# First step of two modulation sums on ScalarE, query rotations two gate units later, in a retention and MLP trunk on eight cores

## The chip, the cores and the metric

The kernel runs on all eight cores of one Trainium2 chip, the same program on each, with other tokens. The cores exchange nothing. The time is the device time of the slowest core in microseconds (us). The engines are called as the profile calls them: PE is TensorE (PEld its weight loads), DVE is VectorE, ACT is ScalarE, POOL is GpSimd, SP is SyncE, which here only issues DMAs.

## The reference, cut to what matters

One layer, batch 1, 1024 tokens, width 1024, 4 heads, everything in float32:

```python
cond = jax.nn.silu(c)
mod = cond @ ada_w[0] + ada_b[0]
sh1, sc1, gt1, sh2, sc2, gt2 = [m[:, None, :] for m in jnp.split(mod, 6, axis=-1)]
h = rms_norm(x, norm_mix_g[0]) * (1.0 + sc1) + sh1
q, k, v, g = jnp.split(h @ ret_w_in[0], [RET_QK, 2 * RET_QK, 2 * RET_QK + RET_V], axis=-1)
q, k = rotate_pairs(q, cos, sin), rotate_pairs(k, cos, sin) * (RET_DK ** -0.5)
o = rms_norm(retention_scan(q, k, v))            # causal, decay per head
x = x + (1.0 + gt1) * ((jax.nn.silu(g) * o) @ ret_w_out[0])
h = rms_norm(x, norm_mlp_g[0]) * (1.0 + sc2) + sh2
x = x + (1.0 + gt2) * (jnp.square(jax.nn.relu(h @ mlp_w1[0])) @ mlp_w2[0])
return rms_norm(x, final_norm_g)
```

The change is about `sc2` and `gt1`, two of the six slices of `mod`, and about the rotation of the queries `q`.

## The kernel before

Each core owns 128 tokens. It makes keys for all 1024 tokens, and queries, gates, outputs and the MLP for its own 128 only. Every matrix comes in as units of 128 x 1024 float32 (512 KB), in one order, `STREAM`, that SP works off: for each unit it waits until the buffer's last content has been used, then issues the DMA. A weight unit is then split in two float32r parts, so that a product is made of three matmuls: ACT writes the high part (`split_hi`, `weights_hi`, line 527), DVE subtracts it for the low part (`split_lo`, `weights_lo`, line 786), and PE waits for both (`wait_split`) and runs `product` (lines 1219 to 1221). `wsplit` has six slots; ACT may begin unit n only when PE has used unit n - 6.

Every engine's order is written out by hand. Units concerned here, in the order of the stream: `W_K23` (units 4 to 7, keys of heads 2 and 3), the eight panels of `sc2`'s matrix, the eight of `gt1`'s and its bias, then `W_Q` (units 8 to 15, Q0 to Q7 below) and `W_G` (units 16 to 31, G0 to G15 below).

- **The sums.** `sc2` and `gt1` are sums over eight panels, each multiplied by a column of `cond` (one number for each partition). The partitions are added up by PE later. `mod_step` does one panel on DVE: panel 0 by a scaled copy (line 928, TENSOR_SCALAR), panels 1 to 7 by multiply and add (line 931, SCALAR_TENSOR_TENSOR), each after the one before. `scale2_steps` fills `sc2_sum`, `gate1_steps` fills `gt1_sum`. Each step also frees a buffer for SP.
- **Key rotations.** `rope(n)` multiplies the keys of one of eight sets out of PSUM by cosine and sine (DVE, lines 955 to 958); POOL subtracts and adds (lines 498, 499). DVE does `rope(3)`, six panels of `sc2`, `rope(4)`, two of `sc2` and four of `gt1`, `rope(5)`, four more and the bias, `rope(6)`, the low parts of Q0 to Q4, `rope(7)`. The last needs the final key matmul of PE.
- **Queries and gates.** PE multiplies Q0 to Q7, then G0 to G3, then `mod_row` (line 1419, adds the partitions of `gt1_sum`), G4 to G7, then turns the rotated queries (line 1446), then G8 to G15. Each `rope_queries(n)` is six DVE instructions (lines 968 to 974) on 128 x 256. DVE does them between low parts: after that of G2 and after that of G3.
- **ACT** makes the high parts of units 4 and 5, copies `h_own` (line 617), then makes those of units 6 and 7 and of the Q and G units. DVE has a queue in order too, so what stands behind a waiting instruction waits as well.

Of the kernel before, what the change touches and what calls it, by code (L numbers as in the profile page):

```python
# [23 lines left out]
ACT = mybir.ActivationFunctionType  # L24
# [23 lines left out]
SH1, SC1, GT1, SH2, SC2, GT2 = range(6)  # L48
# [8 lines left out]
W_K01, W_K23, W_Q, W_G = 0, 4, 8, 16  # L57
# [8 lines left out]
def mod1_units(kt):  # L66
    return [("mod1", kt, i) for i in range(2)]


STREAM = [("xt", tile) for tile in range(TT // 2)] + mod1_units(0) + [("w", W_K01)] + mod1_units(1)  # L70
# [23 lines left out]
STREAM += [("w", w) for w in range(W_MLP, N_WEIGHTS)]  # L94

POS = {unit: p for p, unit in enumerate(STREAM)}

# [18 lines left out]
SLOT, BEFORE, TURN, last_in = [], [], [], {}  # L118
released = {i: POS["w", W_V + 3] + 0.5 for i, (name, _) in enumerate(SLOTS) if name in ("rows0", "rows4")}
for p, unit in enumerate(STREAM):  # L120
    usable = [i for i, (name, _) in enumerate(SLOTS) if POS[SLOT_GROUPS[name][1]] <= p <= POS[SLOT_GROUPS[name][2]]]
    slot = min(usable, key=lambda i: released.get(i, -1))
# [10 lines left out]
def through(unit):  # L133

    return SPLIT_INDEX[unit] + 1


def summed_through(unit):

    return sum(x[0] in ("mod", "bias") and x[1] in (SC2, GT1, SH2, GT2) for x in STREAM[:POS[unit] + 1])  # L140

H_ORDER = [(0, 0), (1, 0), (0, 1), (1, 1)] + [(kt, part) for kt in range(2, KT) for part in range(2)]
# [49 lines left out]
def build(nc, xtok, vec, mod1, mod, bias, weights, gfin, trig_d, trig_own_d, table_d, col_d, eye, out):  # L194
    ctx = ExitStack()
    with ctx:
        def sem(name):
            return ctx.enter_context(nc.semaphore(name))

        def sb(name, shape, dt=F32, into=ctx):  # L200
            return into.enter_context(nc.sbuf_tensor(name, shape, dt))
# [60 lines left out]
        with ExitStack() as c:  # L262
# [4 lines left out]
            gt1_sum = sb("gt1_sum", [P, D], into=c)  # L267
# [10 lines left out]
        sc2_sum = sb("sc2_sum", [P, D])  # L278
# [3 lines left out]
        cond = sb("cond", [P, KT])  # L282
# [28 lines left out]
        h_made, h_hi, h_lo = sem("h_made"), sem("h_hi"), sem("h_lo")  # L311

        cond_cols_done = sem("cond_cols_done")
        mod1_acc, mod1_read, mod1_summed, mod1_gathered, mods1_done = sem("mod1_acc"), sem("mod1_read"), sem("mod1_summed"), sem("mod1_gathered"), sem("mods1_done")
        mod_added = sem("mod_added")
        h_own_done = sem("h_own_done")
        k_done, k_read, roped = sem("k_done"), sem("k_read"), sem("roped")
        q_read, q_roped, qt_done, qt_read = sem("q_read"), sem("q_roped"), sem("qt_done"), sem("qt_read")
# [46 lines left out]
        def half(n):  # L365
            return slice(n * HALF, (n + 1) * HALF)

        def chunk(n):
            return slice(n * P, (n + 1) * P)

        def mod1_panel(kt, k):
            p = POS["mod1", kt, k // 4]
            return staged_unit(p)[:, (k % 4) * 2 * P:(k % 4 + 1) * 2 * P]
# [10 lines left out]
        def squared_through(i):  # L384

            by = SQUARED_BY[i]
            return squared[by], sum(other == by for other in SQUARED_BY[:i + 1])
# [4 lines left out]
        def arrived(p):  # L392
            return staged[SLOT[p]], 16 * (TURN[p] + 1)

        def staged_unit(p):
            name, i = SLOTS[SLOT[p]]
            return slots_in[name][:, i, :]

        def split_part(s, part):
            return wsplit[:, s % SPLIT_SLOTS, part, :]  # L400

        def split_done(unit):
            return split, through(unit)
# [18 lines left out]
        @block.sync  # L422
        def _(sp):
            for p, unit in enumerate(STREAM):
                if unit == ("w", W_Q):
                    sp.wait_ge(mod1_acc, 2 * 3)
                    sp.dma_start(trig_own[:, :, :, :], trig_own_d).then_inc(trig_own_in, 16)
                if unit == ("w", W_K23):
                    sp.wait_ge(xt_turned, 2 * TT)
                    sp.wait_ge(*squared_through(6))  # L430
                    sp.wait_ge(*squared_through(7))
                    sp.dma_start(trig[:, :, :], trig_d).then_inc(trig_in, 16)
                    sp.dma_start(col[:, :, :], col_d).then_inc(trig_in, 16)
                group = SLOTS[SLOT[p]][0]
                free_after = SLOT_GROUPS[group][3]
                if BEFORE[p] is None and free_after:

                    if free_after == "first half":

                        sp.wait_ge(k_done, 5)  # L440
                    else:
                        sp.wait_ge(unit_used, through(free_after))
                    sp.wait_ge(h_own_done, 1)
                elif BEFORE[p] is not None:

                    before = STREAM[BEFORE[p]]
                    if before[0] == "xt":
                        sp.wait_ge(xt_turned, 2 * (before[1] + 1))
                        sp.wait_ge(*squared_through(before[1]))
                    elif before[0] == "mod1":  # L450
                        sp.wait_ge(mod1_acc, 2 * before[1] + before[2] + 1)
                    elif before[0] in ("mod", "bias"):
                        sp.wait_ge(mod_added, summed_through(before))
                    else:
                        sp.wait_ge(*split_done(before))
                if unit[0] == "bias":
                    sp.dma_start(staged_unit(p)[0:1, :], bias[unit[1] // 4:unit[1] // 4 + 1, :]).then_inc(staged[SLOT[p]], 16)
                    continue
                if unit[0] == "mod1":
                    source = mod1[unit[1], unit[2]]  # L460
                elif unit[0] == "mod":
                    source = mod[unit[1] - GT1, unit[2]]
                elif unit[0] in ("x", "xt"):
                    source = xtok[unit[1]]
                else:
                    source = weights[unit[1]]
                sp.dma_start(staged_unit(p), source).then_inc(staged[SLOT[p]], 16)
            sp.wait_ge(out_made[0], 1)
            sp.dma_start(out[:, half(0)], result[:, half(0)]).then_inc(out_stored, 16)
            sp.wait_ge(out_stored, 32)  # L470
# [43 lines left out]
        def _(act):  # L514
            def split_hi(unit):

                s, p = SPLIT_INDEX[unit], POS[unit]
                act.wait_ge(*arrived(p))
# [10 lines left out]
            def first_unit_hi(i):  # L529

                unit = ("w", W_K01)
                act.wait_ge(*arrived(POS[unit]))
                act.activation(split_part(0, 0)[:, half(i)], staged_unit(POS[unit])[:, half(i)], ACT.Copy)\
                    .then_inc((first_hi, hi_made)[i], 1)

            def weights_hi(first, count):
                for w in range(first, first + count):
                    split_hi(("w", w))
# [77 lines left out]
            for x in range(2):  # L616
                last = act.activation(h_own[:, x, :, :], xt[:, 0, x, :, chunk(0)].bitcast(F32), ACT.Copy)
            last.then_inc(h_own_done, 1)
            weights_hi(W_K23 + 2, 2)
            weights_hi(W_Q, 2)  # L620
            weights_hi(W_Q + 2, KT - 2)

# [109 lines left out]
            for j in range(4):  # L732
# [3 lines left out]
                               scale=gains[:, 1, 4 + j:5 + j], bias=shifts[:, 1, 4 + j:5 + j]).then_inc(h2_made[1], 1)  # L736
# [45 lines left out]
        def _(dve):  # L782
# [23 lines left out]
            def weights_lo(first, count):  # L806
                for w in range(first, first + count):
                    split_lo(("w", w))
# [114 lines left out]
            def mod_step(m, k, into):  # L923

                panel = staged_unit(POS["mod", m, k])
                dve.wait_ge(*arrived(POS["mod", m, k]))
                if k == 0:
                    v.tensor_scalar(into, panel, cond[:, 0:1], None, ALU.mult).then_inc(mod_added, 1)
                else:
                    dve.wait_ge(mod_added, summed_through(("mod", m, k - 1)))  # L930
                    v.scalar_tensor_tensor(into, panel, cond[:, k:k + 1], into, ALU.mult, ALU.add).then_inc(mod_added, 1)  # L931

            def bias_step(m, into):

                p = POS["bias", m]
                dve.wait_ge(*arrived(p))
                dve.wait_ge(mod_added, summed_through(("mod", m, KT - 1)))
                v.tensor_tensor(into[0:1, :], into[0:1, :], staged_unit(p)[0:1, :], ALU.add).then_inc(mod_added, 1)
# [35 lines left out]
                v.tensor_tensor(to[:, :, 1, :], to[:, :, 1, :], odd_cos, ALU.add).then_inc(q_roped, 1)  # L974

            def scale2_steps(first, count):
                for k in range(first, first + count):
                    mod_step(SC2, k, sc2_sum[:, :])

            def gate1_steps(first, count):  # L980
                for k in range(first, first + count):
                    mod_step(GT1, k, gt1_sum[:, :])

            rope(0)
# [16 lines left out]
            rope(7)  # L1001
            weights_lo(W_Q + 5, 1)
            weights_lo(W_Q + 6, 2)
            weights_lo(W_G, 3)
            rope_queries(0)
            weights_lo(W_G + 3, 1)
            rope_queries(1)
            weights_lo(W_G + 4, 12)

            def token_unit(i):  # L1010

# [636 lines left out]
```

## Time and profile before

| | us |
|---|---|
| median of 3 runs | 376.0 (375.31 to 376.45) |
| the profiled execution, its own time | 375.64 |
| its span on the slowest core, core 2 | 373.8 |
| spans of the eight cores | 371.3 to 373.8 |

The profile is of core 2. Its span runs from the first to the last instruction; the execution's own time is 1.84 us longer. PE is busy in 356.3 us of the span. A PE matmul's end is modelled and two overlap, so its pace is read from the starts of matmuls that follow each other. Times of rows count from the start of the span.

### The profile page before, as it was taken

The numbers are of one execution on the slowest core, as the hardware profiler recorded it, in microseconds if no ns is written. First come the engines' busy times: TensorE is split into PE (matmuls) and PEld (weight loads), VectorE is DVE, ScalarE is ACT, GpSimd is POOL, SyncE is SP. The second block draws the span as 40 slices with busy tenths as digits, with TensorE's granted clock in tenths as the row PEclk, the third lists the DMA queues.
The fourth block names the chain that finished last, engine by engine and source line by source line (L and its number), as shares of the span: only waits on it lengthen the run. The fifth ranks groups of instructions, "written<-read, shape, count | busy, mean of one in ns | idle before, by whom it ended". The sixth has DMA issues, their size and how long they took to land.

```text
span 373.8 us, 4970 instructions; the slowest of 8 cores (371.3 to 373.8 us)
## 1 busy us (share of the span) xinstructions
PE 356.3 (95%) x1820; PEld 292.9 (78%) x1820; DVE 306.8 (82%) x398; ACT 214.5 (57%) x306; POOL 44.3 (12%) x35
## 2 busy tenths in 40 slices
PE   0999999999999999999999999999999999999993
PEld 0887777888888877899888888788877888888883
DVE  0567675989999999937999599599969998898885
ACT  1666343520013667656722298688479996987942
POOL 0102000085433910000000000120000000000000
PEclk9999999999999999999999999999999999999997
DMA  7999998713669999999799999679999999999911
GB/s 189 326 337 339 335 314 273 258 68 122 181 200 269 331 338 343 338 307 343 203 304 336 324 350 304 228 199 305 336 343 343 316 325 328 354 345 304 313 57 56
DMA packets 29052, 104.52 MB, mean 280 GB/s; under 512 B 3490, under 2 KB 3618, under 8 KB 28900
## 3 DMA queue, kind: packets, MB, share of 16 engines
q1 hardware_dynamic: 28228, 102.54, 84.1%
q0 software_dynamic: 368, 1.31, 1.2%
q10 hardware_dynamic: 432, 0.36, 0.3%
q8 instruction: 14, 0.23, 0.2%
q14 instruction: 10, 0.08, 0.1%
HBM read 103.67 MB, written 0.52 MB: 279 GB/s over the span
## 4 chain that ended last, share of the span: by engine, by line
PE 51%; issue 28%; DVE 16%; DMA 2%; ACT 1%; POOL 1%; POOLq 0%; ACTq 0%; DVEq 0%
PE bank L1219 13%; PE bank L1221 13%; PE bank L1220 12%; DVE wsplit L786 4%; PE bank L1459 4%; DVE sc_sum L931 3%; DVE gt_sum L931 3%; PE bank L1243 3%; DMA vecs<-vec_in 2%; PE bank L1270 2%; DVE krot L956 1%; PE bank L1470 1%; DVE scratch L958 1%; PE bank L1259 1%; DVE scratch L957 1%
## 5 line engine op out<-in xcount | busy, mean ns | idle before, releaser
L527 ACT ACTIVATE wsplit<-stage 128x1024 fp32r<-128x1024 f32 x51 | 52.8, 1060 | 60.5 <-DMA stage<-weights_in 40.4
L786 DVE TENSOR_TENSOR wsplit<-stage,wsplit 128x1024 fp32r<-128x1024 f32 x51 | 63.2, 1268 | 8.6 <-ACT wsplit L527 8.3
L1219 PE MATMUL bank<-xt,wsplit 128*128 128x512 f32 x128 | 51.4, 401 | 0.8 <-DVE xt L857 0.8
L1221 PE MATMUL bank<-xt,wsplit 128*128 128x512 f32 x128 | 49.9, 390 | 0.0
L1220 PE MATMUL bank<-xt,wsplit 128*128 128x512 f32 x128 | 49.9, 390 | 0.0
L786 DVE TENSOR_TENSOR wsplit<-mlp_stage,wsplit 128x1024 fp32r<-128x1024 f32 x31 | 35.9, 1218 | 0.8 <-ACT wsplit L527 0.8
L527 ACT ACTIVATE wsplit<-mlp_stage 128x1024 fp32r<-128x1024 f32 x31 | 31.3, 1057 | 2.2 <-PE bank L1221 2.1
L1219 PEld LDWEIGHTS bank<-xt,wsplit 128*128 128x128 f32 x128 | 24.0, 188 | 7.6 <-issue 1.8
L1221 PEld LDWEIGHTS bank<-xt,wsplit 128*128 128x128 f32 x128 | 24.0, 188 | 5.2
L786 DVE TENSOR_TENSOR wsplit<-rows_stage,wsplit 128x1024 fp32r<-128x1024 f32 x23 | 27.2, 1220 | 0.7 <-ACT wsplit L527 0.2
L1220 PEld LDWEIGHTS bank<-xt,wsplit 128*128 128x128 f32 x128 | 24.1, 188 | 4.4
L498 POOL TENSOR_TENSOR krot<-krot,scratch 128x512 f32<-128x512 f32 x8 | 19.3, 2417 | 66.1 <-DVE scratch L958 66.0
L1219 PE MATMUL bank<-wsplit,h2t 128*128 128x512 f32 x64 | 25.5, 398 | 0.3 <-DVE wsplit L786 0.3
L1219 PE MATMUL bank<-wsplit,hid_t 128*128 128x512 f32 (+1 forms) x68 | 25.7, 378 | 0.0
L1221 PE MATMUL bank<-wsplit,hid_t 128*128 128x512 f32 (+1 forms) x68 | 25.6, 377 | 0.0
L1220 PE MATMUL bank<-wsplit,hid_t 128*128 128x512 f32 (+1 forms) x68 | 25.6, 377 | 0.0
L1221 PE MATMUL bank<-wsplit,h2t 128*128 128x512 f32 x64 | 25.0, 390 | 0.0
L1220 PE MATMUL bank<-wsplit,h2t 128*128 128x512 f32 x64 | 24.9, 389 | 0.0
L527 ACT ACTIVATE wsplit<-rows_stage 128x1024 fp32r<-128x1024 f32 x23 | 23.6, 1063 | 2.2 <-PE bank L1221 2.1
L1221 PE MATMUL bank<-sc,wsplit 128*128 128x512 f32 x64 | 24.9, 389 | 0.0
L1220 PE MATMUL bank<-sc,wsplit 128*128 128x512 f32 x64 | 24.9, 389 | 0.0
L1219 PE MATMUL bank<-sc,wsplit 128*128 128x512 f32 x64 | 24.9, 389 | 0.0
(204 smaller groups left out, 760.2 us busy)
## 6 DMA issues: line engine op xcount, KB each, us to landing
stage<-weights_in SPq DMA_DIRECT2D x51, 512.0 KB, 11.3
mlp_stage<-weights_in SPq DMA_DIRECT2D x31, 512.0 KB, 18.1
stage<-mod_in SPq DMA_DIRECT2D x23, 512.0 KB, 11.6
rows_stage<-weights_in SPq DMA_DIRECT2D x23, 512.0 KB, 16.8
keys_stage<-mod_in SPq DMA_DIRECT2D x11, 512.0 KB, 14.2
zt_stage<-weights_in SPq DMA_DIRECT2D x11, 512.0 KB, 10.6
stage<-xtok_in SPq DMA_DIRECT2D x7, 512.0 KB, 13.9
x_stage<-weights_in SPq DMA_DIRECT2D x6, 512.0 KB, 9.1
```

The source lines that it names most:

```text
L498: pool.tensor_tensor(k_even, k_even, odd_sin, ALU.subtract)
L527: act.activation(split_part(s, 0), staged_unit(p), ACT.Copy).then_inc(hi_made, 1)
L786: return v.tensor_tensor(into, value, high.bitcast(F32), ALU.subtract)
L931: v.scalar_tensor_tensor(into, panel, cond[:, k:k + 1], into, ALU.mult, ALU.add).then_inc(mod_added, 1)
L956: v.tensor_tensor(k_odd, even, sin, ALU.mult)
L957: v.tensor_tensor(odd_sin, odd, sin, ALU.mult)
L1219: mm(into, stationary(0), moving(0), start=start, stop=False)
L1220: mm(into, stationary(0), moving(1), start=False, stop=False)
L1221: return mm(into, stationary(1), moving(0), start=False, stop=stop)
L1243: last = nc.tensor.transpose(bank[XT_BANKS[j]][:, chunk(a)], staged_unit(POS["xt", i])[:, chunk(4 * n + a)], ident[:, :])
L1270: last = mm(mod1_sum(kt)[g * QUAD:(g + 1) * QUAD, :], cond_cols[:, GROUPS * i + g, :], mod1_panel(kt, GROUPS * i + g), start=i == 0, stop= ...
L1459: last = mm(bank[SCORE_BANKS[n]][:, chunk(i)], krot[:, h, a, chunk(4 * b + i)], qt[:, 2 * h + a, :], start=a == 0, stop=a == 1)
```

## The change

ACT now makes panel 0 of `sc2_sum` and panel 0 of `gt1_sum`, as a copy with a scale (`mod_begin`). The first stands behind the copies of `h_own` and ahead of the high part of unit 6; the second behind that of unit 7, and it waits for `h_lo` too, since `gt1_sum` lies where `norms` lay. A new semaphore, `mod_begun`, tells of both. DVE's panel 1 waits for it, and so does SP where a buffer last held one of these two panels; `mod_added` no longer counts them. On DVE, `rope_queries(0)` now follows the low part of G4 in place of G2, and `rope_queries(1)` that of G6 in place of G3.

```diff
+BEGUN = [("mod", SC2, 0), ("mod", GT1, 0)]
 def summed_through(unit):
-    return sum(x[0] in ("mod", "bias") and x[1] in (SC2, GT1, SH2, GT2) for x in STREAM[:POS[unit] + 1])
+    return sum(x[0] in ("mod", "bias") and x not in BEGUN for x in STREAM[:POS[unit] + 1])
...
+                    elif before in BEGUN:
+                        sp.wait_ge(mod_begun, BEGUN.index(before) + 1)
...
+            def mod_begin(m, into):
+
+                act.wait_ge(*arrived(POS["mod", m, 0]))
+                act.activation(into, staged_unit(POS["mod", m, 0]), ACT.Copy, scale=cond[:, 0:1]).then_inc(mod_begun, 1)
+
+            mod_begin(SC2, sc2_sum[:, :])
             weights_hi(W_K23 + 2, 2)
+            act.wait_ge(h_lo, len(H_ORDER))
+            mod_begin(GT1, gt1_sum[:, :])
             weights_hi(W_Q, 2)
...
-                    dve.wait_ge(mod_added, summed_through(("mod", m, k - 1)))
+                    if ("mod", m, k - 1) in BEGUN:
+                        dve.wait_ge(mod_begun, BEGUN.index(("mod", m, k - 1)) + 1)
+                    else:
+                        dve.wait_ge(mod_added, summed_through(("mod", m, k - 1)))
...
             def scale2_steps(first, count):
-                for k in range(first, first + count):
+                for k in range(max(first, 1), first + count):
...
             def gate1_steps(first, count):
-                for k in range(first, first + count):
+                for k in range(max(first, 1), first + count):
...
-            weights_lo(W_G, 3)
+            weights_lo(W_G, 5)
             rope_queries(0)
-            weights_lo(W_G + 3, 1)
+            weights_lo(W_G + 5, 2)
             rope_queries(1)
-            weights_lo(W_G + 4, 12)
+            weights_lo(W_G + 7, 9)
```

DVE's order around the query rotations. Lines 786 and 798 are the low parts (those of `x_stage` are G4 and G5, of `z_stage` G6 and G7), lines 968 to 974 and 983 to 989 one `rope_queries`. Before:

```order
103 L786 TENSOR_TENSOR wsplit<-stage,wsplit 128x1024 x5
104 L968 TENSOR_TENSOR qrot<-bank,trig_own 128x2x128
105 L969 TENSOR_TENSOR qrot<-bank,trig_own 128x2x128
106 L970 TENSOR_TENSOR gate<-bank,trig_own 128x256
107 L971 TENSOR_TENSOR gate<-bank,trig_own 128x256
108 L973 TENSOR_TENSOR qrot<-qrot,gate 128x2x128
109 L974 TENSOR_TENSOR qrot<-qrot,gate 128x2x128
110 L786 TENSOR_TENSOR wsplit<-stage,wsplit 128x1024
111 L968 TENSOR_TENSOR qrot<-bank,trig_own 128x2x128
```

And with the change, the same place of DVE's order:

```order
101 L798 TENSOR_TENSOR wsplit<-stage,wsplit 128x1024 x6
102 L798 TENSOR_TENSOR wsplit<-x_stage,wsplit 128x1024
103 L983 TENSOR_TENSOR qrot<-bank,trig_own 128x2x128
104 L984 TENSOR_TENSOR qrot<-bank,trig_own 128x2x128
105 L985 TENSOR_TENSOR gate<-bank,trig_own 128x256
106 L986 TENSOR_TENSOR gate<-bank,trig_own 128x256
107 L988 TENSOR_TENSOR qrot<-qrot,gate 128x2x128
108 L989 TENSOR_TENSOR qrot<-qrot,gate 128x2x128
109 L798 TENSOR_TENSOR wsplit<-x_stage,wsplit 128x1024
110 L798 TENSOR_TENSOR wsplit<-z_stage,wsplit 128x1024
111 L983 TENSOR_TENSOR qrot<-bank,trig_own 128x2x128
```

The low parts of G3 and G4 now stand ahead of the first rotation, and those of G5 and G6 between the two; the last of the gates before the query transposes on PE, G7, follows the second.

ACT's order around the copies of `h_own` (line 617 before, 620 after). Lines 527 and 530 are high parts. Before:

```order
36 L527 ACTIVATE wsplit<-stage 128x1024 x2
37 L617 ACTIVATE h_own<-xt 128x1024 x2
38 L527 ACTIVATE wsplit<-stage 128x1024 x4
39 L527 ACTIVATE wsplit<-zt_stage 128x1024 x4
40 L527 ACTIVATE wsplit<-stage 128x1024 x6
```

With the change:

```order
36 L530 ACTIVATE wsplit<-stage 128x1024 x2
37 L620 ACTIVATE h_own<-xt 128x1024 x2
38 L626 ACTIVATE sc_sum<-stage,cond 128x1024
39 L530 ACTIVATE wsplit<-stage 128x1024 x2
40 L626 ACTIVATE gt_sum<-stage,cond 128x1024
41 L530 ACTIVATE wsplit<-stage 128x1024 x2
```

Line 626 is the new scaled copy: one ahead of the high parts of units 6 and 7, one behind them and ahead of Q0.

## Rows read from the trace of the kernel before

**Rows 1.** The page's part 1: busy us (share of the span) x instructions.

```profile
PE 356.3 (95%) x1820; PEld 292.9 (78%) x1820; DVE 306.8 (82%) x398; ACT 214.5 (57%) x306; POOL 44.3 (12%) x35
```

**Rows 2.** Waits of PE from 44 us on: us in total, times, longest us.

```profile
PE bank L1219 <- DVE wsplit L786: 1.2, 2, 0.9
```

**Rows 3.** Stretches: us, busy us (instructions) of PE, clock, DMA share, GB/s.

```profile
120.00:139.00 19.00, 19.00 (x85) 1.00 1.00 329
139.00:142.00 3.00, 2.10 (x9) 1.00 1.01 343
142.00:175.00 33.00, 33.00 (x213) 1.00 1.00 332
```

**Rows 4.** Timeline of PE: start us, us, operation, count, [idle before <-releaser].

```profile
137.71 0.39 PE L1219 MATMUL bank<-wsplit,h_own 128*128 128x512 f32 x1
...
138.84 0.39 PE L1221 MATMUL bank<-wsplit,h_own 128*128 128x512 f32 x1
140.13 0.50 PE L1219 MATMUL bank<-wsplit,h_own 128*128 128x512 f32 x1 [0.90 <-DVE wsplit L786]
...
141.63 1.88 PE L1419 MATMUL bank<-gt_sum,ones 128*128 128x512 f32 x4
...
147.60 0.39 PE L1219 MATMUL bank<-wsplit,h_own 128*128 128x512 f32 x1
...
148.97 1.03 PE L1446 MATMUL bank<-ident,qrot 128*128 128x128 f32 x8
```

**Rows 5.** Timeline of PE on core 6, the same matmul.

```profile
139.08 0.50 PE L1219 MATMUL bank<-wsplit,h_own 128*128 128x512 f32 x1 [0.94 <-DVE wsplit L786]
```

**Rows 6.** Timeline of DVE, 85 to 126 us; the first sc_sum and gt_sum rows are panel 0.

```profile
85.28 0.74 DVE L928 TENSOR_SCALAR sc_sum<-stage,cond 128x1024 f32<-128x1024 f32 x1
86.12 7.13 DVE L931 SCALAR_TENSOR_TENSOR sc_sum<-keys_stage,cond,sc_sum 128x1024 f32<-128x1024 f32 x4
...
98.46 2.12 DVE L931 SCALAR_TENSOR_TENSOR sc_sum<-stage,cond,sc_sum 128x1024 f32<-128x1024 f32 x1
100.51 1.77 DVE L928 TENSOR_SCALAR gt_sum<-stage,cond 128x1024 f32<-128x1024 f32 x1
102.39 1.28 DVE L931 SCALAR_TENSOR_TENSOR gt_sum<-stage,cond,gt_sum 128x1024 f32<-128x1024 f32 x1
...
124.20 1.21 DVE L786 TENSOR_TENSOR wsplit<-zt_stage,wsplit 128x1024 fp32r<-128x1024 f32 x1
125.33 0.67 DVE L955 TENSOR_TENSOR krot<-bank,trig 128x512 f32<-128x512 f32 x1
```

**Rows 7.** Timeline of DVE, 128 to 147 us: low parts of Q6, G3, G7, and a query rotation's start.

```profile
128.86 2.32 DVE L786 TENSOR_TENSOR wsplit<-stage,wsplit 128x1024 fp32r<-128x1024 f32 x1
...
136.74 0.41 DVE L968 TENSOR_TENSOR qrot<-bank,trig_own 128x256 f32<-128x256 f32 x1
...
138.86 1.22 DVE L786 TENSOR_TENSOR wsplit<-stage,wsplit 128x1024 fp32r<-128x1024 f32 x1
...
145.52 1.22 DVE L786 TENSOR_TENSOR wsplit<-z_stage,wsplit 128x1024 fp32r<-128x1024 f32 x1
```

**Rows 8.** Timeline of ACT: high parts of units 6, Q0, Q5, G7; a scaled copy (L525).

```profile
76.74 1.06 ACT L527 ACTIVATE wsplit<-stage 128x1024 fp32r<-128x1024 f32 x1 [4.88 <-PE bank L1221]
...
110.79 1.06 ACT L527 ACTIVATE wsplit<-stage 128x1024 fp32r<-128x1024 f32 x1 [31.63 <-DMA stage<-weights_in]
...
124.34 1.06 ACT L527 ACTIVATE wsplit<-zt_stage 128x1024 fp32r<-128x1024 f32 x1 [1.66 <-PE bank L1221]
...
140.11 1.06 ACT L527 ACTIVATE wsplit<-z_stage 128x1024 fp32r<-128x1024 f32 x1 [0.81 <-DMA z_stage<-weights_in]
...
154.47 1.15 ACT L525 ACTIVATE wsplit<-stage,rcol 128x1024 fp32r<-128x1024 f32 x1
```

**Rows 9.** Timeline of POOL: parts of the key rotations 4, 6 and 7.

```profile
99.46 2.27 POOL L499 TENSOR_TENSOR krot<-krot,scratch 128x512 f32<-128x512 f32 x1
...
119.81 6.76 POOL L498 TENSOR_TENSOR krot<-krot,scratch 128x512 f32<-128x512 f32 x1 [6.26 <-DVE scratch L958]
126.54 1.29 POOL L499 TENSOR_TENSOR krot<-krot,scratch 128x512 f32<-128x512 f32 x1
...
128.59 1.50 POOL L498 TENSOR_TENSOR krot<-krot,scratch 128x512 f32<-128x512 f32 x1
```

**Rows 10.** DMA issues in 48.9 to 49.2 us, panel 0 of sc2: KB, us to landing.

```profile
stage<-mod_in SPq DMA_DIRECT2D x1, 512.0 KB, 14.4
```

**Rows 11.** DMA issues in 79.3 to 79.8 us, panel 0 of gt1: KB, us to landing.

```profile
stage<-mod_in SPq DMA_DIRECT2D x1, 512.0 KB, 3.5
```

More of the change, by code:

```diff
@@ L314, in build @@
         mod1_acc, mod1_read, mod1_summed, mod1_gathered, mods1_done = sem("mod1_acc"), sem("mod1_read"), sem("mod1_summed"), sem("mod1_gathered"), sem("mods1_done")
-        mod_added = sem("mod_added")
+        mod_added, mod_begun = sem("mod_added"), sem("mod_begun")
         h_own_done = sem("h_own_done")
```

## The prediction

> **What bounds the kernel now.** I read the page's busy shares first [rows 1], then PE's waits [rows 2], then stretches [rows 3], then single instructions. PE is busy in 356.3 of 373.8 us. The reader should look for whether PE ever stops, since a stop is all that other engines can give back. Behind 44 us it waits twice, 1.2 us together, both times for a low part from DVE [rows 2]; around the change the stretches 120 to 139 and 142 to 175 have no idle PE time and that from 139 to 142 has 0.9 us [rows 3]. The stop is at G3. The last unit before it begins at 137.71 and ends with the matmul of 138.84, so a matmul takes (138.84 - 137.71) / 5 = 0.226 us. G3 would begin at 139.07; it begins at 140.13, released by the low part that ran from 138.86 to 140.08 [rows 4, 7]. Two units of six matmuls from 137.71 would bring `mod_row` to 140.42; it starts at 141.63 [rows 4]. The stop costs 1.2 us, with the slower first matmul (0.50 us) in it. It isn't a quirk of core 2: on core 6 the same matmul shows 0.94 us of idle time [rows 5]. Whatever this change can bring, it brings there, and 1.2 us is the ceiling: 0.32%.
>
> **The rotations moved behind G4 and G6.** In DVE's queue one rotation stands between the low parts of G2 and G3 and takes 138.86 - 136.74 = 2.12 us [rows 7]. Moved away, G3's low part starts at 136.74 and is done by 137.96, 1.1 us ahead of PE's 139.07. So this part alone ends the stop at G3. What is late next is G7: the second rotation, 2.12 us, still stands ahead of its low part, and that part ends where it did, at 145.52 + 1.22 = 146.74 [rows 7]. PE, 1.2 us earlier, wants G7 at 147.60 - 1.20 = 146.40 [rows 4]. Alone, this part would give back 0.34 us there and win 0.86 us.
>
> **The two first panels, taken off DVE.** For `sc2` DVE loses the step from 85.28 to 86.12, 0.84 us with the gap behind it [rows 6]. For `gt1` it loses the one from 100.51 to 102.39, 1.88 us, but not all of it: that step was long (1.77 us against 0.74) because POOL's subtraction and addition of rotation 4 ran from 99.46 to 101.73 [rows 6, 9]. POOL's work stays, and the next step will meet it. A step that meets it takes 2.12 us, one that doesn't 1.28 [rows 6], so 0.84 us come back: 1.88 - 0.84 = 1.04 us are won. Together 1.88 us. The bounds are 1.04 us (a further step meets POOL after rotation 3 as well) and 2.72 us (POOL's turn costs nothing); I take 1.88, since the same two POOL operations stand behind each rotation.
>
> **Where that gain ends.** Rotation 6 and the low parts of Q0 to Q4 all come 1.88 us earlier if their high parts do; Q0's high part waits for a DMA [rows 8] whose buffer DVE's sums free, so it comes earlier with them. Q4's low part would end at 125.33 - 1.88 = 123.45. But rotation 7 needs PE's last key matmul, and PE doesn't move here. ACT's high part of Q5 starts at 124.34, released by that same matmul [rows 8]. Rotation 7 so starts at 124.3 in place of 125.33 [rows 6], and only 1.03 us of the 1.88 reach the gates. That is why the uncertainty of the step before counts little: from 1.04 us on, the result is the same.
>
> **The new course, added up.** The queue position behind G2 moves from 136.74 to 135.71. From there, with 1.13 us from one low part to the next (125.33 - 124.20, [rows 6]): G3 at 135.71, G4 at 136.84, first rotation 137.97 to 140.09, G5 and G6 to 142.35, second rotation to 144.47, G7 from 144.47 to 145.69. PE wants G3 at 139.07 and G7 at 146.40: 2.1 us and 0.7 us to spare. Its query transposes, 148.97 - 1.20 = 147.77 [rows 4], want the rotations of 144.47. G7's high part ends at 141.17 [rows 8] and isn't late either. Behind G7, DVE is 146.74 - 145.69 = 1.05 us earlier and PE 1.2; the rows to 175 us show no PE wait that DVE could have caused [rows 3], and what follows is paced by PE, so I carry the 1.2 us to the end.
>
> **What is added.** ACT gets two scaled copies. The nearest row is 1.15 us [rows 8]. The first is covered by the 4.88 us that ACT waits for PE ahead of unit 6's high part; its panel was issued at 48.9 us and landed 14.4 us later, at 63.3 [rows 8, 10], so it doesn't wait. If that cover were gone, 1.15 us would go onto unit 6 and with it onto PE. The second lies in the 31.63 us ahead of Q0; its panel, issued at 79.5, lands at 82.9 [rows 8, 11], 18 us before DVE wants the sum. Queued behind its wait is only Q0, not due before 110. SP waits for these two copies where it waited for DVE; both come earlier than DVE's, and it issues the same DMAs in the same order. POOL's queue isn't touched. Cost: zero, at most 1.15 us.
>
> By engine time the exchange looks bad: 0.74 us on DVE becomes 1.15 on ACT [rows 6, 8]. The Trainium skill, Perfetto Trace Analysis, Optimizing Scalar/DVE Operations, says that DVE is the faster one where it has a performance mode, and that the move may pay all the same if DVE is saturated. If ACT were the bound, two such moves would cost 2 x 0.41 = 0.8 us by these rows and the time would be 376.8; the 4.88 and 31.63 us of idle ACT decide for the trace.
>
> **Sum.** 375.64 (the profiled execution) - 1.2 = 374.4. That execution lies 0.36 us under the median of the runs, 376.0, so the median should be 374.8, and the span of core 2 372.6. A change of 0.3%, 1.13 us, is about what a measurement of this kernel can tell from none, and 1.2 us lies almost on it.
>
> **Rivals.**
> *G7 is late.* POOL's rotation 6 met DVE's run of Q0 to Q4 and waited it out: its subtraction took 6.76 us where an unhindered operation takes 1.29, and the low parts kept 1.2 us [rows 6, 9]. In rotation 7 it went the other way: Q6's low part took 2.32 us while POOL's operation took 1.50 [rows 7, 9]. If rotation 6 now takes turns too, two low parts cost 1.1 us more each; Q4 ends at 123.45 + 2.2 = 125.65, rotation 7 starts 1.35 us later than above and G7's low part ends at 147.04, 0.64 us late. Net gain 0.56: 375.4. For it: starts on DVE shift against POOL's. Against: Q0's low part still follows rotation 6 directly, so POOL's request should fall on the same place in it.
> The Trainium skill, SBUF — State Buffer, section SBUF: two separate sides, has the port that both share as an exclusive lock for one whole instruction, taken by whoever starts first. By that rule POOL gets in after one low part and 375.4 would be the answer; the 6.76 us speak against it for this place.
> *Slower.* The same contest, lost more often. G7's low part makes PE lose more than 1.2 us once it ends behind 146.40 + 1.2 = 147.60, that is once rotation 7 starts behind 124.3 + (147.60 - 145.69) = 126.2. From 123.45 that is 2.8 us, three further turns at 1.1: two at rotation 6 and one in the sums. Then rotation 7 starts at 126.75, G7 ends at 148.14, PE waits 1.74, net +0.5: 376.5. Nothing in the trace shows three.
> *It does nothing.* The stop at G3 moves to another unit at full size, for instance a landing that comes as late as before: 376.0. Against: of G7, the last to land of these, the high part is done at 141.17, 5.2 us ahead of PE's 146.40 [rows 8].
> *More than 1.2.* Only if PE's second wait, 1.2 - 0.9 = 0.3 us [rows 2], goes too: 374.5. It lies in the MLP's start, paced by PE; little speaks for it.
>
> **Chances.** Full gain 0.75, more 0.04, G7 late 0.10, nothing 0.06, slower 0.05. The forecast of 374.8 lies 0.07 us beyond the bound of 0.3%, so the full gain counts a little over half as faster (0.42) and the rest as same (0.33). Faster 0.42 + 0.04 + 0.02 of the late G7 = 0.48; same 0.33 + 0.08 + 0.06 + part of the slower case, 0.02 = 0.49; slower 0.03. Range: 374.8 with 0.9 us below it (the runs of before spread over 1.1 us) and up to 375.9, which takes in the late G7.
>
> **What would show it.** In the changed profile PE's matmul of G3 follows the last of G2 after 0.23 us, and PE waits once behind 44 us, not twice. DVE has two TENSOR_SCALAR rows of panels less there, idles some 0.8 us before rotation 7, and that rotation starts about 124.3. The two ACT copies take 1.15 us, the first inside the wait before unit 6, whose start stays. G7's low part ends 0.7 us before its matmul. Wrong would be: a PE wait at G3 or G7, a late unit 6, or low parts of Q0 to Q4 at 2.3 us.

## The result: 374.39 us after 376.0, and the profile after

| | before | changed |
|---|---|---|
| median, us | 376.0 (375.31 to 376.45) | 374.39 (lowest 374.13) |
| ratio | | 0.9961, 95% interval 0.9947 to 0.9975 |
| profiled execution, own time, us | 375.64 | 374.5 |
| span of its slowest core, us | 373.8 (core 2) | 372.7 (core 1) |

The interval means 0.9 to 2.0 us less. One of the five runs of the changed kernel, at 390.25, had cores 0 and 1 at a lower clock over the whole span and is left out of the ratio; in four experiments below (rotations alone, copies alone, order alone, the table's DMA) and the kernel before beside them, times stand near 396 us for the same reason, so their courses, a measure explained next, are those of cores 2, 3, 6 and 7, which kept the full clock.

Spans of single cores differ by 2.5 us in one execution, since they begin differently: before the change the last key matmul starts at 121.26 us on core 5 and at 123.85 on core 2. So I also give **PE's course**, from the start of the last key matmul (the last one that reads `xt`) to the end of PE's last matmul. On core 2 before that is 367.58 - 123.85 = 243.73 us. The eight cores give 243.73 to 243.84 before and 242.44 to 242.51 after: 1.3 us less on each of them. These are the two ends on core 1 of the changed kernel, from the timeline of PE (start us, us, operation):

```profile
124.00 0.39 PE L1236 MATMUL bank<-xt,wsplit 128*128 128x512 f32 x1
...
366.19 0.28 PE L1236 MATMUL bank<-wsplit,hid_t 128*128 128x256 f32 x1
```

366.47 - 124.00 = 242.47. The waits of PE from 44 us on and the stretches that answer to [rows 2, 3]:

```profile
PE bank L1234 <- DVE wsplit L798: 0.3, 1, 0.3
```

```profile
120.00:139.00 19.00, 19.00 (x86) 15.73 (x85) 18.84 (x18) 12.71 (x13) 11.25 (x5) 1.00 0.98 335
139.00:142.00 3.00, 3.00 (x13) 2.00 (x11) 2.96 (x7) 0.14 (x1) 0.00 (x0) 1.00 1.02 340
142.00:175.00 33.00, 33.00 (x215) 29.52 (x214) 24.37 (x51) 22.68 (x50) 0.00 (x0) 1.00 0.99 331
```

Behind the length of a stretch stand PE, PEld, DVE, ACT and POOL in this order. PE's idle time between 139 and 142 us is gone, and one wait is left, in the MLP. The matmuls that answer to [rows 4]: the last of G2 begins at 138.96 and G3's first at 139.18, 0.22 us later and with no wait; `mod_row` (now line 1434) and G7 follow.

```profile
138.96 0.39 PE L1236 MATMUL bank<-wsplit,h_own 128*128 128x512 f32 x1
139.18 0.39 PE L1234 MATMUL bank<-wsplit,h_own 128*128 128x512 f32 x1
...
140.55 1.88 PE L1434 MATMUL bank<-gt_sum,ones 128*128 128x512 f32 x4
...
146.39 0.42 PE L1234 MATMUL bank<-wsplit,h_own 128*128 128x512 f32 x1
```

DVE, answering to [rows 6, 7]: the first step of each sum is gone; then come the low part of Q4, the start of rotation 7 (line 970), and the low parts of Q6 and G7.

```profile
85.42 7.13 DVE L946 SCALAR_TENSOR_TENSOR sc_sum<-keys_stage,cond,sc_sum 128x1024 f32<-128x1024 f32 x4
...
99.80 2.31 DVE L946 SCALAR_TENSOR_TENSOR gt_sum<-stage,cond,gt_sum 128x1024 f32<-128x1024 f32 x1
...
122.86 2.08 DVE L798 TENSOR_TENSOR wsplit<-zt_stage,wsplit 128x1024 fp32r<-128x1024 f32 x1 [0.16 <-ACT wsplit L530]
124.86 0.68 DVE L970 TENSOR_TENSOR krot<-bank,trig 128x512 f32<-128x512 f32 x1
...
128.39 2.31 DVE L798 TENSOR_TENSOR wsplit<-stage,wsplit 128x1024 fp32r<-128x1024 f32 x1
...
145.03 1.22 DVE L798 TENSOR_TENSOR wsplit<-z_stage,wsplit 128x1024 fp32r<-128x1024 f32 x1
```

G7's low part ends at 146.25 and its matmul starts at 146.39, 0.14 us later (0.10 to 0.14 on the eight cores). That is nearly no room: where PE did wait, at G3 before, it started 0.05 us behind the low part's end, so 0.05 to 0.1 us is left. The rows of ACT [rows 8] and of POOL [rows 9] now:

```profile
71.91 1.14 ACT L626 ACTIVATE sc_sum<-stage,cond 128x1024 f32<-128x1024 f32 x1
76.88 1.06 ACT L530 ACTIVATE wsplit<-stage 128x1024 fp32r<-128x1024 f32 x1 [3.84 <-PE bank L1236]
...
83.22 1.15 ACT L626 ACTIVATE gt_sum<-stage,cond 128x1024 f32<-128x1024 f32 x1 [3.92 <-DMA stage<-mod_in]
...
121.76 1.06 ACT L530 ACTIVATE wsplit<-zt_stage 128x1024 fp32r<-128x1024 f32 x1 [1.66 <-PE bank L1236]
```

```profile
118.24 5.62 POOL L501 TENSOR_TENSOR krot<-krot,scratch 128x512 f32<-128x512 f32 x1 [6.26 <-DVE scratch L973]
```

The first copy took what ACT waited ahead of unit 6 from 4.88 to 3.84 us. The high part of Q4 starts at 121.76, released by PE, and ends 0.04 us before its low part starts: DVE has a gap of 0.16 us there, and in it POOL's operation, waiting since 118.24, gets its turn.

### The profile page after: what moved, and what is told of

It is laid out like the page before. It is cut to its first block, busy times and chain, and to the rows that moved or that the text cites. A ratio compares the mean times of both kernels' runs of the same rounds, so it can differ in the third digit from the quotient of the medians.

```text
span 372.7 us, 4971 instructions; the slowest of 8 cores (370.1 to 372.7 us)
## 1 busy us (share of the span) xinstructions
PE 356.2 (96%) x1820; PEld 293.3 (79%) x1820; DVE 306.2 (82%) x396; ACT 216.4 (58%) x308; POOL 45.4 (12%) x35
## 4 chain that ended last, share of the span: by engine, by line
PE 68%; issue 26%; DMA 2%; DVE 1%; ACT 1%; POOL 1%; POOLq 0%; ACTq 0%; DVEq 0%
PE bank L1234 19%; PE bank L1236 18%; PE bank L1235 18%; PE bank L1474 4%; PE bank L1258 3%; DMA vecs<-vec_in 2%; PE bank L1285 2%; PE bank L1485 1%; PE bank L1274 1%; PE bank L1527 1%; PE bank L1268 1%; PE bank L1434 0%; PE bank L1439 0%; POOL o_sq L481 0%; PE bank L1294 0%
```

## The experiments

Each was run beside the kernel before on the same chip.

### Each part alone

The rotations alone, on the kernel before:

```diff
-            weights_lo(W_G, 3)
+            weights_lo(W_G, 5)
             rope_queries(0)
-            weights_lo(W_G + 3, 1)
+            weights_lo(W_G + 5, 2)
             rope_queries(1)
-            weights_lo(W_G + 4, 12)
+            weights_lo(W_G + 7, 9)
```

> The kernel before with the query rotations moved behind G4 and G6, and nothing given to ACT. The measure is PE's course from the start of its last key matmul to the end of its last matmul: 243.8 us before, 242.5 us with the whole change, within 0.1 us on every core. Theory A (the gain is the stop at G3, and G7 is next): G3's stop goes, but G7's low part ends where it did before, at 146.74 in the times of before, where PE wants G7 at 146.2, so PE waits about 0.5 us at G7: 243.1, and the time is 0.7 us under the kernel before. Theory B (the rotations' place alone decides, G7 has room): 242.5, 1.3 us under before. Theory C (the copies on ACT bring the gain, the place is indifferent): 243.8, no gain.

Measured: course 243.06 to 243.11, 0.7 us under before; ratio 0.9994 (0.9964 to 1.0023), which alone could not tell it from no change. The low part of G7 on core 3 and the matmul behind it:

```profile
145.83 1.22 DVE L786 TENSOR_TENSOR wsplit<-z_stage,wsplit 128x1024 fp32r<-128x1024 f32 x1
```

```profile
146.33 0.39 PE L1221 MATMUL bank<-wsplit,h_own 128*128 128x512 f32 x1
147.10 0.50 PE L1219 MATMUL bank<-wsplit,h_own 128*128 128x512 f32 x1 [0.39 <-DVE wsplit L786]
```

The stop has moved from G3 to G7, and is smaller. Theory A's 243.1 holds; B and C fall. The other half, the changed kernel with the rotations back at their old places:

```diff
-            weights_lo(W_G, 5)
+            weights_lo(W_G, 3)
             rope_queries(0)
-            weights_lo(W_G + 5, 2)
+            weights_lo(W_G + 3, 1)
             rope_queries(1)
-            weights_lo(W_G + 7, 9)
+            weights_lo(W_G + 4, 12)
```

> The changed kernel with the query rotations back behind G2 and G3; ACT keeps its two copies. In the changed kernel rotation 7 came 0.6 us earlier against PE's last key matmul. Theory A (PE follows DVE at G3 and G4 for as long as DVE is late): both low parts come 0.6 us earlier, the stop at G3 shrinks to about 0.4 us, and G4's low part, behind the second rotation, then ends later than PE wants it: 243.2, 0.6 us under before. Theory C (the copies bring all of it): 242.5, 1.3 us under before. Theory B (the rotations' place alone decides): 243.8, no gain.

Measured: course 243.09 to 243.24, 0.6 us under before; ratio 0.9971 (0.9950 to 0.9993). On core 6 the stop at G3 is still there, with 0.33 us of idle time:

```profile
138.71 0.50 PE L1234 MATMUL bank<-wsplit,h_own 128*128 128x512 f32 x1 [0.33 <-DVE wsplit L798]
```

Each part alone brings about half of the 1.3 us, and the two add up to it.

### The order alone, one unit later

On the kernel before, the second rotation behind G7:

```diff
-            weights_lo(W_G, 3)
+            weights_lo(W_G, 5)
             rope_queries(0)
-            weights_lo(W_G + 3, 1)
+            weights_lo(W_G + 5, 3)
             rope_queries(1)
-            weights_lo(W_G + 4, 12)
+            weights_lo(W_G + 8, 8)
```

> The kernel before with the first query rotation behind G4 and the second behind G7, no copies on ACT. Theory A (only the order in DVE's queue counts, since PE wants the rotations no earlier than its transposes behind G7): G3 and G7 are in time, the second rotation ends 0.9 us ahead of the transposes, and PE's course is 242.5, 1.3 us under before, without any work taken off DVE. Rival D (the transposes become the late step, since DVE's work ends no earlier than before): 243.0 or more.

Measured: course 242.37 to 242.49; ratio 0.9959 (0.9939 to 0.9979). PE's waits on core 3:

```profile
PE bank L1219 <- DVE wsplit L786: 0.3, 1, 0.3
```

This is the whole gain of the change without the copies on ACT; the one wait left is the one in the MLP. G7's low part ends 20.75 us behind the start of the last key matmul, 1.5 us earlier than in the changed kernel, and the transposes still find both rotations done. With the second rotation ahead of G7 the copies are worth 0.6 us; with it behind G7 PE waits for nothing there that they could shorten. (The copies together with this order were not run.)

### How much room G7 has

The changed kernel with two more multiplications on DVE behind rotation 7:

```diff
...
             rope(7)
+            for n in range(2):
+                dve.wait_ge(padded, n)
+                v.tensor_tensor(gt2_sum[:, :], trig[:, 0, :], trig[:, 1, :], ALU.mult).then_inc(padded, 1)
             weights_lo(W_Q + 5, 1)
...
+            dve.wait_ge(padded, 2)
             token_unit(0)
```

> The changed kernel with two further multiplications of 128 x 1024 on DVE behind rotation 7, ahead of Q5's low part; their result is overwritten before it is used. It tests the point from which DVE's lateness makes the change a loss. In the changed kernel G7's low part ends 22.27 us behind the start of the last key matmul; in the kernel with the rotations alone it ended at 22.89, and PE's course was longer by the same 0.62 us. Theory A (G7 has no room left, PE follows DVE one for one): the two steps cost 2.4 to 2.6 us, the course is 242.5 + 2.5 = 245.0, which is 1.2 us over the kernel before. Rival (G7 has the 0.7 us of room that the prediction gave it): 244.3, 0.5 us over.

Measured: ratio 1.0051 (1.0035 to 1.0068), 377.56 us. On cores 2, 3 and 4 G7's low part ends 2.25 us later than in the changed kernel and the course is 244.73 to 244.80, 2.3 us longer: one for one, as theory A has it. But most of it isn't lost at G7: the stop itself now falls at Q5, whose low part stands right behind the two steps, and `mod_row` already starts 2.1 us later. At G7 PE waits once more, its matmul starting 0.05 us behind the low part's end, and the rest is lost there. On the other five cores the course is 246.1. This is core 5: timeline of PE, then PE's stretches (us, busy us, clock, DMA share, GB/s).

```profile
132.83 0.50 PE L1238 MATMUL bank<-wsplit,h_own 128*128 128x512 f32 x1 [1.79 <-DVE wsplit L798]
133.17 0.40 PE L1239 MATMUL bank<-wsplit,h_own 128*128 128x512 f32 x1
...
135.38 0.63 PE L1240 MATMUL bank<-wsplit,h_own 128*128 128x512 f32 x1
135.80 0.63 PE L1238 MATMUL bank<-wsplit,h_own 128*128 128x512 f32 x1
```

```profile
120.00:132.00 12.00, 11.05 (x49) 1.00 1.02 327
132.00:136.00 4.00, 3.17 (x10) 0.76 0.98 336
136.00:138.00 2.00, 2.00 (x8) 0.62 1.08 350
138.00:200.00 62.00, 62.00 (x340) 1.00 0.89 292
```

Behind the stop of 1.8 us the matmuls come 0.42 us apart for a while, at the lower of the two clock levels, where 0.227 us is the pace. That costs these cores a further 1.4 us, and the slowest core is one of them.

### The cover of the first copy

The changed kernel with the first scaled copy made eight times:

```diff
...
+            act.wait_ge(*arrived(POS["mod", SC2, 0]))
+            for n in range(7):
+                act.wait_ge(padded, n)
+                act.activation(sc2_sum[:, :], staged_unit(POS["mod", SC2, 0]), ACT.Copy, scale=cond[:, 0:1]).then_inc(padded, 1)
+            act.wait_ge(padded, 7)
             mod_begin(SC2, sc2_sum[:, :])
```

> The changed kernel with the first scaled copy on ACT made eight times, one behind the other, in place of once. ACT waited 3.8 us for PE behind the one copy; seven more, at 1.1 to 1.3 us each, make the high part of unit 6 about 4.5 us late. The prediction's text had the cost of a lost cover go onto unit 6 and with it onto PE: PE would then wait inside the key matmuls. Theory G (unit 6 has room on PE, 6 us, and DVE's queue has none): no wait inside the key matmuls, all of DVE's chain is some 4 us later, and PE loses that behind the last key matmul: course 246 to 247.

Measured: ACT, PE's waits from 44 us on, then POOL's rotation 6 and DVE's low parts of Q2 to Q4, all on core 6.

```profile
79.67 1.15 ACT L626 ACTIVATE sc_sum<-stage,cond 128x1024 f32<-128x1024 f32 x1
80.73 1.99 ACT L530 ACTIVATE wsplit<-stage 128x1024 fp32r<-128x1024 f32 x2
```

```profile
PE bank L1239 <- DVE wsplit L803: 2.1, 5, 0.6
```

```profile
121.69 6.76 POOL L501 TENSOR_TENSOR krot<-krot,scratch 128x512 f32<-128x512 f32 x1 [6.26 <-DVE scratch L978]
```

```profile
123.81 3.48 DVE L803 TENSOR_TENSOR wsplit<-zt_stage,wsplit 128x1024 fp32r<-128x1024 f32 x3
```

Unit 6's high part is some 4 us late, and no wait of PE lies within the key matmuls: the first comes 7.4 us behind the last of them, at Q5, and on core 6 three more follow at Q6, Q7 and G7. Rotation 6 starts 4.0 us later than in the changed kernel, rotation 7 only 2.9 us later; G7's low part ends 2.9 us later, and the course is 245.35 to 245.46, 2.9 us longer. Theory G's place is right; its 246 to 247 was too much by what came back between the two rotations. With DVE 4 us later, the high parts are ready for it: the gap of 0.16 us ahead of Q4's low part is gone, and POOL waits through all five low parts again (6.76 us), on every core. The five take 1.1 us less than in the changed kernel.

### Who wins the port, DVE or POOL

On the kernel before, the table's DMA moved on POOL from ahead of its last rotation to behind it:

```diff
-                if n == 2 * HEADS - 1:
-                    pool.wait_ge(unit_used, through(("w", W_Q - 1)))
-                    pool.wait_ge(h_own_done, 1)
-                    pool.dma_start(table[:, :, :], table_d).then_inc(table_in, 16)
...
                 pool.tensor_tensor(k_odd, k_odd, odd_cos, ALU.add).then_inc(roped, 1)
+            pool.wait_ge(unit_used, through(("w", W_Q - 1)))
+            pool.wait_ge(h_own_done, 1)
+            pool.dma_start(table[:, :, :], table_d).then_inc(table_in, 16)
```

> The kernel before, with POOL's own DMA of the table issued behind its last key rotation in place of ahead of it. The question is why two low parts (Q6, Q7) took 2.31 us beside POOL's rotation 7, while five (Q0 to Q4) kept 1.2 us beside rotation 6 and POOL waited 6.77 us. Theory E (the DMA that POOL issues ahead of rotation 7 sets where in a low part POOL's request falls, and that decides who wins): without it POOL waits, Q6 and Q7 take 1.2 us, DVE is 2.2 us earlier at the gates, the stop at G3 goes, and PE's course is 242.5, 1.3 us under before. Theory F (it is a matter of the DVE instructions or buffers of that place): Q6 and Q7 stay at 2.3 us and the course stays at 243.8, no change.

Measured: course 243.72 to 243.78, ratio 1.0002 (0.9961 to 1.0043). Core 6, POOL's rotations 6 and 7, then Q6's low part:

```profile
119.30 6.76 POOL L493 TENSOR_TENSOR krot<-krot,scratch 128x512 f32<-128x512 f32 x1 [6.26 <-DVE scratch L956]
126.03 1.29 POOL L494 TENSOR_TENSOR krot<-krot,scratch 128x512 f32<-128x512 f32 x1
127.37 2.22 POOL L493 TENSOR_TENSOR krot<-krot,scratch 128x512 f32<-128x512 f32 x1
```

```profile
128.35 2.32 DVE L784 TENSOR_TENSOR wsplit<-stage,wsplit 128x1024 fp32r<-128x1024 f32 x1
```

Theory E falls: with no DMA ahead of it, POOL still gets in between Q5 and Q6. Why it gets in there and not between Q0 and Q1 stays open.

### The wait that was left, and a version without the copies

The changed kernel with one low part of the MLP moved:

```diff
-            for j in range(4, KT):
+            h2_low(4)
+            split_lo(mlp_unit(0, 4))
+            for j in range(5, KT):
                 h2_low(j)
...
-                    if (i, kt) >= (0, 4):
+                    if (i, kt) >= (0, 5):
                         split_lo(mlp_unit(i, kt))
```

> The changed kernel with one low part of the MLP's first block, that of its fifth unit, moved on DVE from behind the last of the eight small low parts of the normed input to behind the fifth. PE's one wait left behind 44 us stands there, 0.26 to 0.32 us, 0.43 us with the slower first matmul. Theory (that wait is DVE's order, and nothing else is late within 0.4 us): the wait goes and the course is 242.05. Rival (the sixth unit or the small low parts are late next): 242.3 to 242.5, no gain.

Measured: 373.8 us, ratio 0.9954 (0.9939 to 0.9969), course 242.22 to 242.33. That is 0.2 us of the 0.4 expected, and between the two theories. The wait is gone from the list, but the next unit starts late: on core 0 its first matmul follows after 0.41 us, 0.18 more than the pace.

```profile
280.49 0.39 PE L1238 MATMUL bank<-wsplit,h2t 128*128 128x512 f32 x1
280.90 0.47 PE L1236 MATMUL bank<-wsplit,h2t 128*128 128x512 f32 x1
```

Last, the kernel before with the rotations behind G4 and G7 and this MLP step, no copies; its diff is the two shown above.

> The kernel before with the query rotations behind G4 and behind G7, no copies on ACT, and the MLP low part moved as in the other run. Theory A says that the order in DVE's queue alone brings the 1.3 us, and the MLP step adds 0.4: course 242.05, 1.7 us under before, a ratio of 0.9955. Rival: the two do not add, since a later step has no room: 242.4, ratio 0.9965.

Measured: 374.05 us, ratio 0.9959 (0.9944 to 0.9974), course 242.17 to 242.24, 1.6 us under before. Its interval lies wholly below 1, so it is faster than the kernel before, by 0.3 to 0.6%. By time it can't be told from the changed kernel with its 0.9961; its course is 0.25 us shorter.

## Why the prediction was right, and where its steps missed

**Right.** The forecast was 374.8 us, the range 373.9 to 375.9, and 374.39 lies in it. The mechanism was one stop of PE at G3, 1.2 us on every core; PE's course became 1.3 us shorter on every core, each part alone brings about half of that, and a third way of clearing DVE's queue brings all of it. The remaining 0.3 us of the 1.6 between the medians is within the interval.

**The 1.2 us** were 0.1 too small. G4 was late before as well, hidden behind `mod_row`, so the list of waits didn't show it: its low part, the first row here, ended at 143.33, and its matmul started at 143.39.

```profile
142.11 1.22 DVE L786 TENSOR_TENSOR wsplit<-x_stage,wsplit 128x1024 fp32r<-128x1024 f32 x1
```

```profile
143.39 0.50 PE L1219 MATMUL bank<-wsplit,h_own 128*128 128x512 f32 x1
```

From `mod_row` to G7 it is 147.60 - 141.63 = 5.97 us before and 146.39 - 140.55 = 5.84 now. The step read the stop from G2 to `mod_row` only.

**The saving on DVE.** For `sc2` 0.84 us were predicted. From rotation 3 to rotation 4 DVE took 94.68 - 82.89 = 11.79 us before and 93.97 - 83.03 = 10.94 after, 0.85. For `gt1` 1.04 were predicted; from rotation 3 to rotation 5 it took 106.49 - 82.89 = 23.60 us before and 104.93 - 83.03 = 21.90 after, 1.70 less in place of 1.88, so 0.85 are left for `gt1`. The step that now meets POOL in panel 0's place takes 2.31 us (99.80), 1.03 more than the 1.28 of one alone, as panel 0 itself took 1.77 - 0.74 = 1.03 more; the text took back only 2.12 - 1.28 = 0.84, from another step.

**"Rotation 7 so starts at 124.3" was the step that failed.** It starts 0.86 us behind the start of the last key matmul, where the text had 0.45; before, it was 1.48. The text let Q4's low part end 1.88 us earlier "if their high parts do". Q4's doesn't: it starts 2.24 us ahead of the last key matmul, and on core 2 before it was 2.23. There it waited for its DMA; now the high parts of Q2 to Q4 are paced by PE's use of the slots (1.66 us of waiting for PE ahead of Q4's). So DVE waits 0.16 us for Q4, POOL takes its turn in that gap, and Q4's low part takes 2.08 us. The gap alone would have cost nothing: at 1.13 us from one low part to the next DVE would have been free at 124.0 (an estimate: 122.86 + 1.13), as the last key matmul starts. POOL's turn made the difference; in the run with eight copies, where the gap is missing, it doesn't come. DVE won 0.62 us by rotation 7 and not 1.03.

**G7's room.** Predicted 0.7 us, measured 0.14 between low part and matmul. 0.41 of the difference is that failed step, and 0.16 comes from PE wanting G7 earlier than `147.60 - 1.20`, the hidden wait at G4 again. The runs show no room: G7's low part 0.62 us later (rotations alone) makes the course 0.6 us longer, all of it lost at G7; 2.25 makes 2.3 and 2.9 makes 2.9, most of it lost at Q5 to Q7, but in both PE waits at G7 again. So the full gain was reached with nothing to spare. That the forecast held in spite of the failed step is luck to that extent: 0.57 us of the 0.7 were used up, and DVE another 0.2 us later at G7 would have taken some of the gain. The 0.86 us that the rotations alone were to win became 0.7, by the hidden wait at G4 again.

**What is added** cost nothing, as said, with ACT's wait ahead of unit 6 down by 1.04 us. But the price of a lost cover was put in the wrong place: "onto unit 6 and with it onto PE". Unit 6 has room on PE; DVE's queue behind it hasn't, and PE pays behind the key matmuls, from Q5 on and again at G7.

**The rivals.** *G7 is late* didn't come in full size, but its mechanism did in part: POOL took one turn in Q0 to Q4, not two and not none. The rule of the Trainium skill, SBUF — State Buffer, section SBUF: two separate sides, that the one who starts first holds the port for one instruction, agrees with the lengths (a low part of 2.31 us is one of 1.2 that waited 1.1). What the text drew from it, that POOL gets in after one low part, doesn't hold at rotation 6: POOL waited through four low parts here and five before. *Slower* decided, in the text, from G7 1.2 us too late; the run with the added DVE steps, G7's low part 2.25 us later, lost 1.0 us by course to the kernel before on the cores that kept their clock, and 2.3 us on those that didn't. No rival of the prediction had a cost of the clock.

## What to carry to other kernels

Where PE waits for one instruction in an in-order queue, look first at what stands ahead of it in that queue and isn't wanted yet: placing the query rotations behind G4 and G7 brought all of the gain that the change brought with work moved to another engine. Then look for the step that is next, and measure its room from the end of the producer to the start of the consumer, since a list of waits leaves out a wait that another instruction's pass hides. A part's worth is what it brings beside the others: 0.7 and 0.6 us alone, 1.3 together, and for the copies nothing left to bring once the order alone has ended PE's wait.

## What was not expected of the hardware

Behind a stop of PE of 1.79 us at Q5 the granted clock fell, to 0.62 in the stretch from 136 to 138 us on core 5, with matmuls 0.42 us apart, and in the same way on cores 0, 1, 6 and 7, for 1.4 us each; on cores 2, 3 and 4 the same stop left it at 1.00. It isn't a matter of the core: in the other three executions of this kernel five, five and three cores show the lower mean clock (0.990 to 0.991 of full speed, where the others have 0.995 to 0.998), and not the same ones. Stops of 0.9 us at G3 in the kernel before, and of 0.2 to 1.0 us several times in the run with eight copies, lowered it on no core.

POOL's operation that meets a run of DVE low parts without a gap was held up for 6.76 us in one place and got in after one low part in another, the same on all eight cores of the kernel before; a gap of some 0.15 us was enough to let it in, on all eight cores of the changed kernel. Even less seems to do: low parts without a gap start 1.13 us apart, and on core 4 of the run with the table's DMA Q4's started 0.05 us later than that, right behind its high part, and POOL got in there (5.62 us), while on the seven other cores it waited 6.76. In the run with eight copies POOL's operation of rotation 7 got in ahead of Q6's low part on seven cores and took 1.5 us; on core 1 it didn't, and took 4.93, until it got in at a low part that started 0.04 us late. Why POOL nearly always gets in between Q5 and Q6 without such a delay isn't settled.
